# One layer of a hybrid attention decoder on eight cores: the orders of three engines replaced, with no instruction added or removed

### Which function is being tuned?

```python
def reference(x, p, w_in, w_out, g_mix, ..., g_subln, w_ple, w_ple_gate, g_ple, g_final):
    h = x                                        # (1, 512, 1024), DEPTH = 1
    u = rmsnorm(h, g_mix)
    proj = einsum('bsd,de->bse', u, w_in)        # 1024 -> 4096
    mq, mk, mv, dq, dk, dv, z = split(proj)      # 6 x 512 columns, z has 1024
    m_out = moba_attention(mq, mk, mv)           # 8 heads of 64, causal, RoPE
    d_out = diff_attention(dq, dk, dv, lam)      # 4 heads, two softmax maps each,
                                                 # a = pr0 - lam * pr1, then RMSNorm per head
    y = concatenate([m_out, d_out]) * silu(z)
    h = h + einsum('bse,ed->bsd', y, w_out)      # 1024 -> 1024
    pe = einsum('bsk,kd->bsd', p, w_ple)         # 256 -> 1024
    gate = sigmoid(einsum('bsd,de->bse', rmsnorm(h, g_ple), w_ple_gate))
    return rmsnorm(h + gate * pe, g_final)
```

### Which lines change?

The written orders of TensorE, ScalarE and VectorE are replaced by others. Every call is there as before with the same operands, the order of transfers (`ORDER`) is the same, and `USES`, from which the release counts follow, is rewritten to fit the new order of TensorE. The diff of TensorE's list is whole; of ScalarE's and VectorE's lists the beginning and the end are shown.

```diff
--- before.py
+++ after.py
@@ -32,9 +32,9 @@
 ORDER = tiles("k00 k01 k02 q00 k03 q01 q02 q03 v00 z00 z01 v01 z02 v02 z03 q10 v03 q11 k10 q12 k11 q13 k12 z10 k13 "
               "v10 z11 z12 z13 v11 out00 v12 v13 out01 out10 out11 ple00 out02 out12 out03 out13 ple10 gate10 "
               "gate00 gate11 gate01 gate02 gate03 gate12 gate13")
-USES = tiles("k00 k01 k02 q00 q01 q02 q03 k03 v00 z00 z01 v01 z02 z03 v02 q10 v03 q11 k10 q12 k11 q13 z10 k12 k13 "
-             "v10 z11 z12 z13 v11 out00 v12 v13 out01 out10 out11 ple00 out02 out12 out03 out13 ple10 gate10 "
-             "gate00 gate11 gate01 gate02 gate03 gate12 gate13")
+USES = tiles("k00 k01 k02 q00 q01 q02 q03 k03 v00 z00 z01 z02 z03 v01 v02 v03 q10 k10 q11 k11 q12 q13 k12 k13 z10 z11 "
+             "z12 z13 v10 v11 out00 v12 v13 out10 out11 ple00 out01 out02 out03 out12 out13 ple10 gate10 gate00 gate11 "
+             "gate01 gate02 gate03 gate12 gate13")
 NT = len(USES)
 RAW = 4
 WARM = 9
@@ -562,109 +562,109 @@
             keys(0, 4)
             turn_table()
             keys(0, 5)
+            token_sums()
+            keys(0, 6)
             own_chunk(0, 0)
-            keys(0, 6)
             own_chunk(0, 1)
             own_chunk(0, 2)
-            token_sums()
             own_chunk(0, 3)
             keys(0, 7)
             values(0, 0)
             values(0, 1)
-            turn_keys(0)
             own_turn(0)
             own_chunk(1, 0)
             own_chunk(1, 1)
+            own_chunk(1, 2)
+            turn_keys(0)
+            values(0, 2)
+            own_chunk(1, 3)
             turn_keys(1)
-            values(0, 2)
+            values(0, 3)
+            values(0, 4)
+            score(0)
+            values(0, 5)
+            values(0, 6)
+            score(1)
             turn_keys(2)
-            score(0)
-            values(0, 3)
-            own_chunk(1, 2)
-            score(1)
+            values(0, 7)
+            own_chunk(2, 0)
             turn_keys(3)
-            values(0, 4)
             score(2)
-            own_chunk(1, 3)
-            values(0, 5)
-            own_chunk(2, 0)
-            values(0, 6)
-            values(0, 7)
-            own_chunk(2, 1)
             keys(1, 0)
             turn_pair(0)
             keys(1, 1)
+            weigh_values(0)
+            own_chunk(2, 1)
             score(3)
-            weigh_values(0)
+            keys(1, 2)
+            weigh_values(1)
+            keys(1, 3)
+            turn_pair(1)
             own_chunk(2, 2)
-            keys(1, 2)
-            turn_pair(1)
-            keys(1, 3)
-            weigh_values(1)
+            own_chunk(2, 3)
+            keys(1, 4)
+            weigh_values(2)
             own_turn(1)
-            own_chunk(2, 3)
-            weigh_values(2)
-            keys(1, 4)
             weigh_values(3)
+            keys(1, 5)
+            keys(1, 6)
+            head_sums()
+            keys(1, 7)
+            head_rstd()
+            values(1, 0)
+            turn_keys(4)
+            own_turn(2)
             own_chunk(3, 0)
-            keys(1, 5)
-            head_sums()
-            keys(1, 6)
-            head_rstd()
-            keys(1, 7)
-            own_turn(2)
-            values(1, 0)
-            values(1, 1)
             own_chunk(3, 1)
-            turn_keys(4)
             own_chunk(3, 2)
+            turn_keys(5)
             own_chunk(3, 3)
             score(4)
-            turn_keys(5)
+            values(1, 1)
+            own_turn(3)
+            turn_keys(6)
+            score(5)
             values(1, 2)
-            turn_keys(6)
             values(1, 3)
-            turn_keys(7)
-            own_turn(3)
-            score(5)
+            score(6)
+            turn_probs(4)
             mix_out(0, 0)
             values(1, 4)
-            score(6)
-            turn_probs(4)
+            turn_probs(5)
+            turn_keys(7)
             values(1, 5)
+            turn_probs(6)
             score(7)
             values(1, 6)
-            turn_probs(5)
             values(1, 7)
-            mix_out(0, 1)
+            turn_probs(7)
             mix_out(1, 0)
-            turn_probs(6)
+            mix_out(1, 1)
             weigh_values(4)
             weigh_values(5)
-            turn_probs(7)
-            mix_out(1, 1)
             weigh_values(6)
+            weigh_values(7)
             embed(0)
-            weigh_values(7)
+            mix_out(0, 1)
             mix_out(0, 2)
+            mix_out(0, 3)
             mix_out(1, 2)
-            mix_out(0, 3)
             mix_out(1, 3)
             turn_h(0)
+            turn_h(1)
             embed(1)
-            turn_h(1)
-            gate(2, 0)
+            turn_h(2)
+            turn_h(3)
             gate(0, 0)
-            gate(1, 0)
-            turn_h(2)
-            gate(1, 1)
-            turn_h(3)
             gate(0, 1)
             gate(0, 2)
             gate(0, 3)
+            gate(1, 0)
+            gate(1, 1)
             gate(1, 2)
+            gate(1, 3)
+            gate(2, 0)
             gate(2, 1)
-            gate(1, 3)
             gate(2, 2)
             gate(2, 3)
 
@@ -869,155 +869,155 @@
             A(scratch[:, :], mhalf[:, 0:1], ACT.Exp)
             first_hi(0)
             x_hi(0)
+            second_hi(0)
             x_hi(1)
+            x_hi(2)
             first_hi(1)
-            x_hi(2)
-            second_hi(0)
             x_hi(3)
+            token_square(0)
             second_hi(1)
-            token_square(0)
             token_square(1)
-            own_operand(0)
+            token_square(2)
             x_hi(4)
-            token_square(2)
             x_hi(5)
-            own_operand(1)
+            weights_hi(2)
+            x_hi(6)
+            x_hi(7)
             token_square(3)
-            x_hi(6)
-            weights_hi(2)
-            x_hi(7)
             token_square(4)
             token_square(5)
             token_square(6)
             x_hi(8)
-            own_operand(2)
+            token_square(7)
             weights_hi(3)
-            table_copy()
+            own_operand(0)
+            own_operand(1)
             weights_hi(4)
-            token_square(7)
             weights_hi(5)
             weights_hi(6)
+            own_operand(2)
+            token_means()
+            table_copy()
             weights_hi(7)
             own_operand(3)
             weights_hi(8)
-            token_means()
             weights_hi(9)
+            own_copy(0)
             k_evict(0, 0)
-            own_copy(0)
             k_evict(0, 1)
...
-            probs_round(7)
             y_round(1)
+            y_round(2)
             weights_hi(45)
-            y_round(2)
             weights_hi(46)
+            h_square(0)
             weights_hi(47)
             h_turned_hi(0)
-            h_square(0)
             h_turned_hi(1)
             h_square(1)
-            weights_hi(48)
             h_turned_hi(2)
             h_turned_hi(3)
-            weights_hi(49)
+            weights_hi(48)
             h_square(2)
             h_square(3)
+            weights_hi(49)
             gate_low(0)
             gate_low(1)
             gate_tanh(0)
             gate_low(2)
             gate_tanh(1)
             gate_tanh(2)
+            gate_tanh(3)
             f_square(0)
-            gate_tanh(3)
             f_square(1)
             f_square(2)
             f_square(3)
@@ -1277,168 +1277,168 @@
             first_lo(0)
             x_lo(0)
             x_lo(1)
+            x_lo(2)
             first_lo(1)
-            x_lo(2)
+            x_lo(3)
             second_lo(0)
-            x_lo(3)
+            x_lo(4)
+            x_lo(5)
             second_lo(1)
             square_sum(1)
-            x_lo(4)
-            square_sum(2)
-            x_lo(5)
             weights_lo(2)
-            square_sum(3)
             x_lo(6)
             x_lo(7)
+            square_sum(2)
+            square_sum(3)
+            x_lo(8)
             square_sum(4)
             square_sum(5)
-            lambda_sums()
             square_sum(6)
+            square_sum(7)
             weights_lo(3)
-            x_lo(8)
             weights_lo(4)
             weights_lo(5)
-            square_sum(7)
+            scales()
             weights_lo(6)
             weights_lo(7)
             weights_lo(8)
-            scales()
             own_sum(0)
+            weights_lo(9)
+            weights_lo(10)
             queries_rotate(0)
...
+            probs_rest(7)
             output_sum(4)
+            output_sum(5)
             weights_lo(43)
-            output_sum(5)
-            probs_rest(7)
             y_start(1)
             output_sum(6)
+            output_sum(7)
             y_rest(1)
+            y_start(2)
             weights_lo(44)
-            output_sum(7)
-            y_start(2)
             y_rest(2)
             weights_lo(45)
             residual_low(0)
             residual_low(1)
             residual(0)
```

(189 more changed lines are left out.)

### Where does the old version spend its time?

How to read it: one execution, slowest core, us unless ns; L and a number is a source line. 1 busy time by engine, 2 the same in 40 slices (tenths; PEclk the granted TensorE clock), 3 DMA queues, 4 the chain that set the end, 5 groups by cost and what they waited for, 6 DMA issues and landing times.

```text
span 168.8 us, 2146 instructions; the slowest of 8 cores (164.6 to 168.8 us)
## 1 busy us (share of the span) xinstructions
PE 156.2 (93%) x741; PEld 127.5 (76%) x741; DVE 120.1 (71%) x211; ACT 105.8 (63%) x179; POOL 4.1 (2%) x11
## 2 busy tenths in 40 slices
PE   6799999999999999999999999999999999899800
PEld 5478878888788888887888887888788888658700
DVE  0367798709877970836877668968666799898891
ACT  3569686559439740735846469479567796547651
POOL 2000000020000000000000010000000000000110
PEclk9999888999999998889999999999999999999995
DMA  5999937982558698030585875555493636430002
GB/s 133 169 317 357 313 157 195 251 301 78 180 184 247 191 222 285 6 124 4 194 260 167 260 274 213 187 188 175 144 299 99 207 139 230 145 124 4 0 0 62
DMA packets 9754, 29.90 MB, mean 177 GB/s; under 512 B 1360, under 2 KB 1808, under 8 KB 9744
## 3 DMA queue, kind: packets, MB, share of 16 engines
q1 hardware_dynamic: 9376, 29.14, 54.8%
q10 hardware_dynamic: 368, 0.63, 1.8%
HBM read 29.50 MB, written 0.26 MB: 176 GB/s over the span
## 4 chain that ended last, share of the span: by engine, by line
PE 80%; DVE 7%; issue 5%; DMA 3%; ACT 2%; POOLq 0%; POOL 0%; ACTq 0%; DVEq 0%
PE vb L314 7%; PE vb L320 7%; PE kb L314 7%; PE vb L317 7%; PE kb L320 7%; PE kb L317 7%; PE ow L372 4%; PE ow L373 4%; DMA raw_all<-in_w_all 3%; PE ou L354 2%; DVE ring L1033 2%; PE ow L314 2%; DVE usplit L1033 1%; PE tr L317 1%; PE tr L314 1%
## 5 line engine op out<-in xcount | busy, mean ns | idle before, releaser
L1033 DVE TENSOR_TENSOR ring<-raw_all,ring 128x1024 fp32r<-128x1024 f32 x44 | 53.1, 1217 | 7.0 <-ACT ring L680 6.8
L680 ACT ACTIVATE ring<-raw_all 128x1024 fp32r<-128x1024 f32 x44 | 45.8, 1054 | 10.5 <-DMA raw_all<-in_w_all 8.8
L314 PE MATMUL vb<-ring,usplit 128*128 128x512 f32 x48 | 20.3, 422 | 0.1
L320 PE MATMUL vb<-ring,usplit 128*128 128x512 f32 x48 | 19.1, 399 | 0.0
L314 PE MATMUL kb<-ring,usplit 128*128 128x512 f32 x48 | 19.1, 398 | 0.0
L320 PE MATMUL kb<-ring,usplit 128*128 128x512 f32 x48 | 19.1, 397 | 0.0
L317 PE MATMUL vb<-ring,usplit 128*128 128x512 f32 x48 | 19.1, 397 | 0.0
L317 PE MATMUL kb<-ring,usplit 128*128 128x512 f32 x48 | 19.0, 397 | 0.0
L372 PE MATMUL ow<-ring,uown 128*128 128x512 f32 x32 | 13.3, 415 | 0.4 <-DVE uown L1155 0.4
L373 PE MATMUL ow<-ring,uown 128*128 128x512 f32 x32 | 12.7, 396 | 0.0
L314 PEld LDWEIGHTS vb<-ring,usplit 128*128 128x128 f32 x48 | 9.3, 193 | 2.1 <-DVE ring L1033 0.5
(11 more groups left out here) (221 smaller groups left out, 315.9 us busy)
## 6 DMA issues: line engine op xcount, KB each, us to landing
raw_all<-in_w_all SPq DMA_DIRECT2D x48, 512.0 KB, 4.8
arena<-in_x_t SPq DMA_DIRECT2D x7, 256.0 KB, 8.5
raw_all<-in_w_all SPq DMA_DIRECT2D x2, 256.0 KB, 8.4
raw_all<-in_w_all ACTq DMA_DIRECT2D x1, 264.0 KB, 4.8
arena<-in_x_t SPq DMA_DIRECT2D x2, 128.0 KB, 4.7
raw_all<-in_w_all ACTq DMA_DIRECT2D x1, 256.0 KB, 6.6
mask<-in_mask_in SPq DMA_DIRECT2D x1, 256.0 KB, 7.6
rope_r<-in_x_own SPq DMA_DIRECT2D x1, 256.0 KB, 6.2
```

Source lines behind the costliest of these rows:

```text
L314: mm(banks[t][:, :], u_h, w_h, start=kt == 0, stop=False)
L320: last = mm(banks[t][:, :], u_l, w_h, start=False, stop=kt == KT - 1)
L680: A(split_slot(j)[0], raw[:, j % RAW, :], ACT.Copy).then_inc(w_hi, 1)
L1033: V_.tensor_tensor(lo, raw[:, j % RAW, :], hi.bitcast(f32), ALU.subtract).then_inc(w_lo, 1)
```

### What were the times without the change?

| | before |
|---|---|
| time, median of 3 runs | 169.68 us (168.83 to 171.31) |
| profiled execution, its own span (slowest of 8 cores) | 168.8 us (the cores: 164.6 to 168.8) |
| TensorE busy | 156.2 us (93%), 741 matmuls |
| VectorE busy | 120.1 us (71%), 211 instructions |
| ScalarE busy | 105.8 us (63%), 179 instructions |
| chain that ended last, by engine | PE 80%, DVE 7%, issue 5%, DMA 3%, ACT 2% |
| mean granted TensorE clock of the slowest core | 0.953 |
| DMA | 29.90 MB, mean 177 GB/s |

### What was predicted before the run?

TensorE, busy 93% of the span, was taken to bound the kernel. Terms -0.3 -0.44 -0.1 -0.6 +0.6, about -0.85 us, took 169.68 to 168.8 us, range 166.8 to 170.8 us.

### Did it help?

The kernel now needs 0.56% more time.

The changed kernel takes 170.32 us (median of 20 executions, 169.36 to 177.27) against 169.45 us for the kernel before (median of 20). The ratio is 1.0056 with a 95% interval of [1.0036, 1.0076]: it is slower by about 0.95 us, while 168.8 us was forecast. Executions in which cores of one die ran at a lower clock, or that took over 1.5% longer than the fastest of their kernel (3 of these 20), are left out of every ratio and average.

A forecast was written before the change was run, and what follows sets the result against it.

The forecast's parts named there:

- What bounds the kernel: Whole kernel: TensorE bounds it, busy for 93% of the span; only its few idle gaps and the tail can move.
- The opening: Start: weight tile 4 comes about 1.6 us later behind all square sums, and TensorE may wait 0.6 us for it.
- The strongest way to the other side: Start and middle: later splits by VectorE add 1 to 2 us more TensorE waits than the end returns; 170.6 us.
- The gap at 80 us: At about 80 us: 0.13 us of TensorE idle and some 0.2 us of late starts can be gained; -0.3 us.
- The wait for y: Output projection: two of its chunks and the embedding product now cover the 0.44 us wait for the rest of y; -0.44 us.
- The residual: First residual: its 0.40 us wait is covered by six matmuls, but two new buffer waits return about 0.3 us; -0.1 us.
- The tail: Behind the last matmul: first gate range whole and first lets VectorE take the last column sum sooner; -0.6 us.
- The clock: Stretches of the profile before: TensorE has work in nearly every one, even where its clock is lowered to 0.81.

The follow-up runs named there:

- the kernel with the new end: Kernel before, with only the new order of the end (from the last value chunk on) on all three engines: 173.08 us, ratio 1.0248 [1.0188, 1.0308].

### Why was the prediction wrong?

The main cause of the measured outcome is the new opening, and in it one call of ScalarE that waits for a transfer. In the new opening ScalarE rounds the first half of weight tile 1 ahead of the second half of the first x piece. On the core shown that weight half landed at about 10.5 us (in the profile of the kernel before it was there by 8.6 us, so the length of the wait differs from one execution to the next). ScalarE, which takes its calls in their written order, stood idle for 4.76 us for it (one core's trace), and TensorE for 3.87 us behind ScalarE, after which matmuls came every 0.43 us in place of 0.23 us for a few microseconds. What TensorE lost before 20 us, in waits and lowered clock together, rose from 1.8 to 5.3 us, mean of eight cores of one profile each. Put into the kernel before by itself, this one call took it to 170.88 us, ratio 1.0133 [1.0068, 1.0197]. With the whole old opening put back, the changed kernel took 169.0 us, ratio 0.9963 [0.9928, 0.9997], where with the new one it has 1.0056 [1.0036, 1.0076]. By the mean of the core spans, averaged over executions, the new opening cost 1.8 us (166.3 against 164.5 us), and all that the change did behind it gave 1.0 us back (164.5 against 165.5 us for the kernel before).

On order within an engine the trace agrees with the Trainium skill (Perfetto Trace Analysis, "Tensor Engine Instruction (MATMUL, LD_WEIGHTS)"), which says that ScalarE and VectorE are strict first-in-first-out: the second half of the x piece, whose transfer was issued ahead of the weight half's, was taken up at 11.11 us, behind the 4.76 us of waiting; in the kernel before both halves were rounded from 5.24 us on.

The forecast was 168.8 us, a gain of 0.85 us; it came out as a loss of 0.95 us. Point by point:

- **What bounds the kernel: right.** TensorE had work nearly everywhere, so a wait put into it is paid in full unless later waits shrink. Its loss between 20 and 80 us fell only from 1.8 to 1.3 us.
- **The opening: the step that failed.** It was forecast as +0.6 us, for the low part of weight tile 4 behind the square sums. ScalarE's list in the opening was in the diff and was not followed call by call against the landing of its transfers; the order of rounding tile 1 and the x piece was not looked at. The opening cost 3.5 us of TensorE's time in the profile and 1.8 us in the average of the executions. The wait for tile 4 itself was real but hidden behind the larger one: with the one call moved back, it showed as 0.3 to 1.2 us on five of the eight cores.
- **The strongest way to the other side: its number by luck, its mechanism in part.** It named later splits by VectorE at the start and in the middle and gave 170.6 us, near the 170.32 us measured. In the changed kernel those waits are mostly hidden (the one for the rotated keys, 0.3 to 0.6 us on three cores), and the large wait is that of ScalarE for a transfer, which it did not name. With that call moved back the splits do cost: besides tile 4, the first transpose of the keys waited 0.2 to 1.4 us on seven of the eight cores, where the kernel before has no such wait.
- **The gap at 80 us, -0.3 us: gone, but paid elsewhere.** The changed kernel lost 1.8 us in place of 1.3 us between 80 and 130 us, part of it in two late starts of about 0.25 us, ahead of a transpose of the keys and behind one of the queries.
- **The wait for y, -0.44 us: too large.** It shrank from 0.44 to 0.28 us; the cover of two output chunks and the embedding did not span the whole chain from the last product to y.
- **The residual, -0.1 us: right within 0.1 us.** The first wait (0.40 us) went, one of 0.20 us came, and the next transposes started some 0.2 us late. The stretch from 130 us to the last matmul as a whole lost 1.2 us in place of 2.3, more than y and the residual explain. Some 0.4 us of it, which was not in the forecast, are late starts of about 0.1 us each at places where the old order alternated transposes and gate products; the remainder was not traced.
- **The tail, -0.6 us: right.** It shrank from 9.04 to 8.36 us, and to 8.36 us as well when the new gate order alone was put into the kernel before.
- **The clock: a reading that did no harm to the sum but would have to the explanation.** The profile before showed stretches at 0.81 of full clock on all cores, most of them between 15 and 80 us. A second profile of the same kernel had none, and 15 timed executions had a mean clock of 0.982 in place of 0.959. The changed kernel's profile, without such stretches, looked 0.8 us shorter (168.0 against 168.8 us in the longest core) though the kernel is slower.

Inside the changed kernel the one call is about half of the opening's cost. Moving it back gave 169.5 us, ratio 1.0024 [0.9993, 1.0055], which by itself overlaps the changed kernel's interval; the mean of the core spans, averaged over executions, fell from 166.3 to 165.4 us, and to 164.5 us with the whole old opening. It returns less there than the 1.8 us that it cost in the kernel before (167.4 against 165.5 us), because the later waits for VectorE come out once TensorE is early. What the second half of the cost consists of stays open in part: the wait for tile 4 is one piece of it.

### What carries over to other kernels?

In an engine that works in written order, place a call that waits for a transfer by when the transfer lands, not by when its result is needed; ahead of it belongs all that already has its data. An order is judged as a whole: a late TensorE hides waits that come out when its delay is mended, and a new end moved into an old middle cost 2.5%, since it relied on softmax work done earlier. Before a difference of two profiles is explained, profile the unchanged kernel twice and see whether the difference is there.

### What did the runs show of the hardware?

- A wait of TensorE of 3.9 us was followed by matmuls at 1.2 GHz: 12 instructions in the stretch from 12 to 16 us, at a mean granted clock of 0.57, where the second profile of the kernel before had 19 or 20 on seven of its cores. So the wait cost more than its length (6.1 us lost before 20 us on this core); the same followed the 3.08 us wait in the kernel with the new end. Half speed near the start is not bound to this wait: in the second profile of the kernel before the matmuls of four cores, too, started every 0.43 us, until between 10.5 and 13 us, behind waits of 1.0 to 1.8 us for their first product. The Trainium skill (TensorE: Matmul & The Clock Gate, "Part 1: The HAM clock gate") describes such a return to half clock after idling, and a start-to-start time of 426.7 ns for 512 columns there, and the 0.43 us of these traces agrees.
- A granted clock of 0.81 on all eight cores appeared in one profile of eight, with stretches that began at about 15 us on every core and came again later on six of them; there matmuls started every 0.26 us. The same page ("Seeing it yourself") gives a third state of 81.2% for dies with three or more cores in dense matmuls. The value agrees; but seven profiles with the same load on all eight cores do not show it, three of them of programs whose first 130 us are the same, and for this kernel the measurement decides.
- The first matmul started between 5.2 and 8.3 us by core and profile, though nothing ahead of it differs between the kernels. That spread of 3 us within a kernel stands beside the 0.95 us that the change cost, so single profiles of two kernels cannot be compared to a microsecond.
